# Gate and up tiles in two token halves: paired products of 128 columns for three pairs, in place of one widened product for two

### What does this kernel compute?

```python
    mixed = (gate_a * y_a + gate_b * y_b) @ w_out[l]
    h = h + rms_norm(mixed, mix_post_g[l])
    u = rms_norm(h, ffn_pre_g[l])
    gt, up = jnp.split(u @ w_ffn_in[l], 2, axis=-1)
    h = h + rms_norm((jax.nn.silu(gt) * up) @ w_ffn_out[l], ffn_post_g[l])
    ...
    # second layer: gate = causal 3-tap convolution of u @ w_gate, then gelu; times u @ w_up; then w_down
```

### What was edited?

`SPLIT_TILES` goes from 2 to 3, so three pairs of gate and up tiles in each of the two feed-forward layers are taken in halves. Each half now takes three products of 128 columns per k (high by high, high by low, low by high). A gate tile and its up tile share one bank: the gate in columns 0 to 255, the up tile in 256 to 511, one accumulation group over both, so the gate is read only when the up tile is done. The addition of bank halves on VectorE is gone. All weaves and the choice of the engines that make the weight units are replaced.

```diff
-SPLIT_TILES = 2
+SPLIT_TILES = 3
...
-MADE = ("dpdpddvddvdqppdddvdddpdvpddpdpvddqppqdddpvqvdpvdpppddpqvdddvpvdpvdvqdpdpqpdddpdppdddvdddddqdddqd"
...
+MADE = ("dpdpddpddvdpdpqdvdqppdppqqdpddddddddvdqppppddvpvppqdppdpdddpddpqddvpppdpvpddpdddddvddvdddqddpddp"
...
-    "out1": "............bb.aa.b..aaaa.aa.b..abaaabb.b...",
+    "out1": ".............b.ba.aba.a.b..aaaab.ba.baaab.......",
...
-    "out2": "b.bbaa.b..aab..a..aaaaabaabb....",
+    "out2": "..bbba.ab.aa.a...aa.abbaa.aabb......",
...
+        PAIR = dict(u1="g1", u2="g2")
...
-                elif kind == "gemm0":
+                elif kind in ("gemm0", "gemm1"):
                     name, n = a
-                    src = SRC[name][0]
-                    b = bank(("gemm", name, n), RINGA[name])
-                    both = b.rearrange("p (a t) -> p a t", a=2)[:, :, 0:128]
+                    src, c, gate = SRC[name][0], int(kind == "gemm1"), ("gemm", PAIR.get(name, name), n)
+                    use = ("gemm", name, n)
+                    b = bank(use, RINGA[name]) if kind == "gemm0" and use == gate else banks.of(gate)
+                    t = slice(128 * c, 128 * c + 128)
+                    out = b[:, 256 * (use != gate):][:, t]
                     for k in range(8):
                         u, o = divmod(BLOCK_AT["gemm", name, n, 0, 8] + k, 8)
                         unit(u)
-                        e.wait_ge(*act.at((src, "h", k, 0)))
-                        e.wait_ge(*dve.at((src, "l", k, 0)))
-                        e.matmul(both, whi(u, o), OPERAND[src][:, k, :, 0:128], start=k == 0, stop=False)
-                elif kind == "gemm1":
...
-                        e.matmul(both, whi(u, o), OPERAND[src][:, k, :, 128:256], start=False, stop=False)
-                        m = e.matmul(b[:, 0:256], wlo(u, o), operand(src, k, 0), start=False, stop=k == 7)
-                        names = ([("used", u)] if o == 7 else []) + ([use] if k == 7 else [])
+                        e.wait_ge(*act.at((src, "h", k, c)))
+                        e.wait_ge(*dve.at((src, "l", k, c)))
+                        m = three(out, whi(u, o), wlo(u, o), operand(src, k, 0)[:, t], operand(src, k, 1)[:, t],
+                                  k == 0 and c == 0 and use == gate, k == 7 and c == 1 and use != gate)
+                        names = ([("used", u)] if o == 7 and c else []) + ([use] if k == 7 and c else [])
...
-                        if i < SPLIT_TILES:
-                            e.wait_ge(*dve.at(("folded", "g1", i)))
-                            e.activation(s0, s0, ACT.Silu).then_inc(*act.up(("gated", name, i)))
...
+                        e.wait_ge(*pe.at(("gemm", "u1" if i < SPLIT_TILES else "g1", i)))
+                        e.activation(s0, banks.of(("gemm", "g1", i))[:, 0:256], ACT.Silu).then_inc(*act.up(("gated", name, i)))
...
-                    if fold:
-                        folded(s1, up).then_inc(*dve.up(("folded", *up[1:])))
-                        banks.ended(up, dve.now())
-                        e.wait_ge(*dve.now())
                     e.wait_ge(*act.at(("gated", name, i)))
-                    e.tensor_tensor(s1, s0, s1 if fold else banks.of(up)[:, 0:256], ALU.mult).then_inc(*dve.up(("prod", name, i)))
+                    e.tensor_tensor(s1, s0, banks.of(held)[:, 256 * paired:256 * paired + 256], ALU.mult).then_inc(*dve.up(("prod", name, i)))
```

More of the change, by code:

```diff
@@ L405 @@
 KORD2 = [2, 3, 4, 5, 6, 7, 0, 1]
-MADE = ("dpdpddvddvdqppdddvdddpdvpddpdpvddqppqdddpvqvdpvdpppddpqvdddvpvdpvdvqdpdpqpdddpdppdddvdddddqdddqd"
-        "pdppdddpdddddddpddpddpqpdddddppvqvpvvdvddpddpppddvdqdpdpvpdpvpddqddddvvddppppppppvddddddddpqdddq"
-        "dpppddvddpdpddddvddqddpddppdvpdpddvpvddvdppppppvdpdppdpddvvpdddpqpddpvdddpqvddvpdvvddd")
+MADE = ("dpdpddpddvdpdpqdvdqppdppqqdpddddddddvdqppppddvpvppqdppdpdddpddpqddvpppdpvpddpdddddvddvdddqddpddp"
+        "dpdddddpvdppvvqddpddqddqddddddvdvddddddddppdvddpvddpdppvpddppvddpddvdddvpddpqddpppppdvddqddddppd"
+        "pdppqvvdpdddvdppppddddpppvdpdvvvpqpdddvdpdppvddvpqdvpvqdppddpdpvdppdvppqddvddqddqppdvd")
 MIX = {
[L410 to L413, removed]
-    "out1": "............bb.aa.b..aaaa.aa.b..abaaabb.b...",
-    "ffn1": "..aa.a.a....bb....aab...a.a..b.a.a..a..a............",
-    "maps": "........cae..ce.ab.gcdeggf.agbd.fadgf.e.fha.acbg.dabefdcbhhehcc.if.dfife..hcabehgabg.mdii.lei.ea"
-            "jbldc.cioh.hjedcdkmomknbb.komlqdnbpcinjlnjiqkmnopljkoeiqkp.qiq.opimp.q.",
-    "out2": "b.bbaa.b..aab..a..aaaaabaabb....",
-    "ffn2": ".a.a.a.a",
+    "scan": ".a.bc.cab..ac.bba..c..abbcc...ba.cb....b.b.c..bb.c.c.b.b.cca..bbc.c..acbd.c.dc.bd.fec...ffef..fe"
+            ".ff..f",
+    "latent": "...a.......a..a...........a..b.eb....fef.dead..gbghbh....h.e..hf..d.gcic...digf.......c..c...i.."
+            "i",
+    "out1": ".............b.ba.aba.a.b..aaaab.ba.baaab.......",
+    "ffn1": "...aa.aa...bb...a.....aaabb.a...a.a.a...............",
+    "maps": ".....c.ca....ed.b..dfefabge.cdagfc.cgcgedecfdagfbagfdeec.hi.dab.hi.bibehdhcc.jeh.gfiebgf.a.kjihb"
+            "a.milmh.okdhaj.nom.na.mmbidkobbenqjjpclqdlqkknnoopepcllqiiq.pip.iqo.mk.",
+    "out2": "..bbba.ab.aa.a...aa.abbaa.aabb......",
+    "ffn2": "a.a.a..a",
 }
@@ L1436, in scalar @@
                         e.wait_ge(*dve.at(("hidden", name, i - 4)))
-                        if i < SPLIT_TILES:
-                            e.wait_ge(*dve.at(("folded", "g1", i)))
-                            e.activation(s0, s0, ACT.Silu).then_inc(*act.up(("gated", name, i)))
[L1440 to L1443, removed]
+                        e.wait_ge(*pe.at(("gemm", "u1" if i < SPLIT_TILES else "g1", i)))
+                        e.activation(s0, banks.of(("gemm", "g1", i))[:, 0:256], ACT.Silu).then_inc(*act.up(("gated", name, i)))
+                        banks.ended(("gemm", "g1", i), act.now())
                     else:
@@ L1523, in vector @@
         def vector(e):
-            def folded(out, use):
-                b = banks.of(use)
-                return e.tensor_reduce(out, b.rearrange("p (a t) -> p t a", a=2), AX.X, ALU.add)
             e.memset(rf(R2[:, 0:512]), 1.0).then_inc(*dve.up("unread"))
@@ L1875, in vector @@
                     up = ("gemm", "u1" if name == "ffn1" else "u2", i)
[L1876 to L1881, removed]
+                    paired = i < SPLIT_TILES
+                    held = ("gemm", "g1" if name == "ffn1" else "g2", i) if paired else up
                     if name == "ffn2":
@@ L1885, in vector @@
                         cw = S_("conv_w").rearrange("p (i n) -> p i n", i=3)
-                        e.wait_ge(*pe.at(use))
-                        if fold:
-                            g = fa(10240 + 256 * (i % 2), 256)
-                            folded(g, use).then_inc(*dve.up(("folded", "g2", i)))
-                            banks.ended(use, dve.now())
-                            e.wait_ge(*dve.now())
+                        e.wait_ge(*pe.at(up if paired else use))
                         e.tensor_scalar(s0, g[:, 0:256], cw[:, 2, i:i + 1], sc("conv_b", i), ALU.mult, ALU.add).then_inc(*dve.up())
@@ L1898, in vector @@
                                                ALU.add).then_inc(*dve.up(("conv", i)))
-                        if not fold:
-                            banks.ended(use, dve.now())
+                        banks.ended(use, dve.now())
                     e.wait_ge(*pe.at(up))
-                    if fold:
-                        folded(s1, up).then_inc(*dve.up(("folded", *up[1:])))
-                        banks.ended(up, dve.now())
-                        e.wait_ge(*dve.now())
                     e.wait_ge(*act.at(("gated", name, i)))
-                    e.tensor_tensor(s1, s0, s1 if fold else banks.of(up)[:, 0:256], ALU.mult).then_inc(*dve.up(("prod", name, i)))
-                    if not fold:
-                        banks.ended(up, dve.now())
+                    e.tensor_tensor(s1, s0, banks.of(held)[:, 256 * paired:256 * paired + 256], ALU.mult).then_inc(*dve.up(("prod", name, i)))
+                    banks.ended(held, dve.now())
                     e.wait_ge(*act.at((src, "h", i)))
```

### What did one profiled run look like?

One profiled execution on the slowest core, in us unless ns is written; L12 is line 12 of the kernel. 1 busy time (PEld: TensorE's weight loads), 2 busy tenths in 40 slices (PEclk: granted clock), 3 DMA queues, 4 the chain that ended last, 5 costly groups with the idle time before them and its releaser, 6 DMA issues.

```text
span 966.5 us, 16793 instructions
## 1 busy us (share of the span) xinstructions
PE 946.3 (98%) x6854; PEld 881.4 (91%) x6854; DVE 624.3 (65%) x1147; ACT 434.9 (45%) x824; POOL 277.3 (29%) x142
## 2 busy tenths in 40 slices
PE   8999999999999989999999999999899999999997
PEld 8879999979999979999999789998799999999996
DVE  5634976557654778534634656686787868765774
ACT  6334123564443475443243735776734343433232
POOL 3202041141023304143134276420142241733210
PEclk9999999999999999999999999999999999999999
DMA  8534323333233546545545444312545555555521
GB/s 304 191 131 178 127 88 132 120 120 132 88 132 132 195 176 218 218 174 200 193 175 178 171 142 175 121 59 100 190 155 196 200 179 212 178 214 179 197 104 43
DMA packets 23499, 155.07 MB, mean 160 GB/s; under 512 B 2672, under 2 KB 3440, under 8 KB 5760
## 3 DMA queue, kind: packets, MB, share of 16 engines
q1 hardware_dynamic: 22704, 151.85, 43.7%
q0 software_dynamic: 576, 2.10, 0.6%
q10 hardware_dynamic: 144, 0.07, 0.0%
HBM read 152.42 MB, written 1.05 MB: 159 GB/s over the span
## 4 chain that ended last, share of the span: by engine, by line
PE 91%; DVE 4%; ACT 3%; issue 1%; DMA 1%; SPq 0%; DVEq 0%; ACTq 0%
PE pb L501 89%; PE pb L504 2%; DVE FA L510 1%; ACT FA L507 1%; ACT R L507 1%; DVE wl L510 1%; DMA sm<-in_sm 1%; ACT wh L507 1%; DVE X L516 1%; DVE R L510 0%; ACT L507 0%; SPq L537 0%; DVE FA L513 0%; DVE wh L525 0%; DVE CQ L510 0%
## 5 line engine op out<-in xcount | busy, mean ns | idle before, releaser
L501 PE MATMUL pb<-R,wh 128*128 128x256 f32 (+1 forms) x3056 | 561.9, 285 | 6.5 <-DVE st L513 2.4
L501 PEld LDWEIGHTS pb<-R,wh 128*128 128x128 f32 x3056 | 477.2, 190 | 16.3 <-ACT FA L507 4.7
L501 PE MATMUL pb<-R,wl 128*128 128x256 f32 (+1 forms) x1528 | 429.3, 282 | 0.0
L510 POOL TENSOR_TENSOR wl<-raw,wh 128x1024 fp32r<-128x1024 f32 (+1 forms) x100 | 245.0, 2457 | 633.8 <-ACT wh L507 473.7
L510 DVE TENSOR_TENSOR wl<-raw,wh 128x1024 fp32r<-128x1024 f32 (+1 forms) x180 | 240.9, 1353 | 108.7 <-ACT wh L507 107.3
L501 PEld LDWEIGHTS pb<-R,wl 128*128 128x128 f32 x1528 | 290.9, 190 | 0.0
L507 ACT ACTIVATE wh<-raw 128x1024 fp32r<-128x1024 f32 (+1 forms) x222 | 227.3, 1046 | 104.0 <-PE pb L501 103.6
L501 PE MATMUL pb<-wh,R 128*128 128x512 f32 (+2 forms) x724 | 234.8, 389 | 3.9 <-DVE FA L525 1.4
L501 PEld LDWEIGHTS pb<-wh,R 128*128 128x128 f32 (+1 forms) x724 | 134.4, 186 | 35.7 <-ACT wh L507 1.8
L501 PE MATMUL pb<-wl,R 128*128 128x512 f32 (+2 forms) x372 | 144.2, 388 | 0.0
L507 ACT ACTIVATE FA<-pb 128x256 f32<-128x256 f32 (+7 forms) x151 | 64.9, 443 | 127.9 <-PE pb L501 117.0
(11 more groups left out here) (115 smaller groups left out, 512.9 us busy)
## 6 DMA issues: line engine op xcount, KB each, us to landing
raw<-in_w SPq DMA_DIRECT2D x138, 1024.0 KB, 4.8
X<-in_x SPq DMA_DIRECT2D x2, 512.0 KB, 4.3
raw<-in_w SPq DMA_DIRECT2D x2, 512.0 KB, 6.7
post<-in_ffn_post SPq DMA_DIRECT2D x2, 512.0 KB, 4.7
post<-in_w POOLq DMA_DIRECT2D x2, 512.0 KB, 4.7
FA<-in_w POOLq DMA_DIRECT2D x2, 512.0 KB, 4.8
out<-X SPq DMA_DIRECT2D x4, 256.0 KB, 2.0
cst<-in_cst SPq DMA_DIRECT2D x1, 799.0 KB, 12.8
```

Of the source, the lines that this page charges most:

```text
L501: return self.real.matmul(*a, **k) if self.real else self
L510: return self.real.tensor_tensor(*a, **k) if self.real else self
```

### How long did it take before?

| | |
|---|---|
| time, median of 3 runs | 968.42 us (967.01 to 968.63) |
| the profiled execution's own time, and its span | 968.4 us, 966.5 us |
| busy share of the span | PE 98%, PEld 91%, VectorE 65%, ScalarE 45%, GpSimd 29% |
| chain that ended last, by engine | PE 91%, VectorE 4%, ScalarE 3% |
| three products of 256 columns (128 x 128 weights) in the steady stretch at 396 us, start to start | 0.36 us |
| granted TensorE clock at 500 to 520 us; at 355 to 360 us; at 688 to 694 us | 1.00; 0.74; 0.83 |

### What was expected?

The prediction took TensorE to bound the kernel almost everywhere (98% busy). From 968 us it added 29 us for narrower products and took off 10 us for waits and slow clock, giving 987 us, range 976 to 995.

### What happened to the run time?

Run time went up by 2.1%.

The changed kernel takes 987.75 us (median of 4 runs, 987.38 to 989.11) against 967.74 us before (4 runs): the ratio is 1.0209, 95% interval 1.0191 to 1.0227. It is slower by 20 us, 2.1%, well clear of the noise.

What follows compares the result with a forecast made beforehand.

Steps and rivals of the forecast that it cites:

- the load sets the price: Split tiles: a 128-column product costs about 0.11 us, its weight load about 108 ns, hardly less than one twice as wide.
- the waits and the half clock behind them: Heads of both feed-forward layers: better filling wins some 5 us a layer, 10 us in all.
- The prediction's own items: Feed-forward heads: TensorE waits 2.4 us (first), about 2.5 us (second); about half clock afterwards, worth nearly 2 us each.
- The fill before the second half of the tokens: Feed-forward heads: work before the second half comes to 15.8 us where some 9 us are open, so waits vanish.
- +29: Twelve split tiles over both layers: each grows by 2.4 us, from 2.9 to 5.3 us, +29 us together.
- the placement: New weaves throughout the kernel: may give or take 2 to 3 us, not counted in the sum.
- What VectorE was spared: Additions taken from VectorE are off the path; no term for them in the sum.

### Why was the prediction right?

**The main cause.** The kernel went from 967.74 to 987.75 us because narrow products cost as much as wide ones. In the two heads of the feed-forward layers twelve gate and up tiles went from 24 products of 256 token columns to 48 products of 128, and a product costs the load of its 128 weight columns, whether it streams 128 tokens or 64. The changed kernel starts them every 0.112 us (90 products in 10.05 us); the wide ones of before start every 0.119 us (in the steady stretch; 0.113 near the end of the head, 48 products from 379.42 to 384.86 us). A tile so costs 5.38 us in place of 2.86, twelve tiles 30.2 us more.

**Load, not width.** The prediction inferred that the load sets the price, about 0.11 us, from plain loads and from products of other operands, and it holds for these fp32r products. With only 64 token columns in most of the products of the split tiles, three of them still started every 0.33 us while the clock was full. With only 64 weight columns and all 128 token columns they started every 0.060 us, and the whole kernel took 966.5 us, 21 us less; this also rules out that narrow products run at half rate per column, as 128 columns would then take 0.107 us. A load of 64 columns is 55 ns shorter than one of 128 (135 against 190 ns). The Trainium skill, "TensorE: Matmul & The Clock Gate", section "LDWEIGHTS (loading the stationary operand)", gives a load as its columns over 1.2, in ns, 107 for 128 columns; the 0.112 us measured here agree with it within 5 ns. The same page of the Trainium skill, section "Back-to-back issue gap", has about 81 ns for a product of 128 columns in a sustained stream; these fp32r products took 112, and the measurement decides.

**What was given back.** The prediction took about 10 us for the waits and the half clock behind them. From the first split product to the end of the tenth tile, the kernel before took 34.63 and 34.02 us, of which ten tiles and eight transposes are 29.4 us at full pace (240 x 0.119 + 8 x 0.11): 5.2 and 4.6 us were lost, 9.8 us together. This is a difference of estimates, good to about 1 us, as the wide products start 0.113 to 0.120 us apart by the place. In the changed kernel the same stretches take 44.27 us each, and its products alone, at full pace, are 44.6 (288 x 0.112 + 96 x 0.119 + 8 x 0.11): nothing is left of the waits, and the granted clock is 1.00 where it was 0.74. So the gain was real and was paid for three times over: +30.2 - 9.8 = +20.4 us, and the traces show +19.9 in these stretches.

**Where the 10 us came from, in part by luck.** The prediction's own items, two waits of 2.4 and 2.5 us and nearly 2 us of slow clock after each, come to just under 9, and it rounded them up. The traces of the kernel before show 4.4 us of waits inside the heads (2.41 and 2.02) and 3.4 us at a clock of 0.50 in each head, which cost half of that, 1.7 us each: 7.8 us. The other 2 us are a source that the prediction did not name: at the start of each head the old form had one product of 0.12 us for each part of the tokens, and VectorE finished these parts some 0.26 us apart, so 9 products took 2.07 us at full clock, about 1 us too many a head. Three narrow products for each part fill that gap. The fill before the second half of the tokens was forecast at 15.8 us, six tile halves; the changed kernel puts five there, 13.59 us. That the sum came within 1 us of the measured time is closer than its terms were: +29 was 30.2, and the placement, left out of the sum, was -0.7.

**The third pair.** It has no share in the gain. With the new form but two pairs, as before, the kernel took 979.97 us, 1.15% more than before; its first half already offered work for four tiles x 2.69 us = 10.8 us where some 9 us were open, and its heads took 39.8 us, of which its products at full pace are 39.5 (192 x 0.112 + 144 x 0.119 + 8 x 0.11): the waits were gone already. The third pair then adds 4.45 us a head for two tiles more in the dear form.

**The placement.** The prediction left 2 to 3 us either way for the new weaves. In the changed kernel no more shows: all that lies outside the two heads comes to -0.7 us, and its heads are accounted for by their products. As a side matter in itself it was underrated, though: the new makers of the weight units and the new weaves, all but those of the two heads, put on the kernel before, cost 7.3 us (median 976.13 against 968.85), and of the 8.0 us by which its span grew 6.1 lie in the heads, where one wait on a unit made by GpSimd was 4.05 us long. So the small estimate held for makers and weaves that were chosen together; for a mixture of old and new it would have been well off.

**What VectorE was spared**, 29.6 us of busy time, shows in no stretch as a gain, as forecast: TensorE was at 98% before and after, and the head times are explained without it. No run tests it alone.

### What carries over to other kernels?

Before a product is cut into narrower ones, compare its start-to-start time with the time of its weight load: here a product of 128 columns cost 0.112 us and one of 256 cost 0.119, so halving the width nearly doubled the price of a token. Filling a wait pays only up to the length of the wait: 10 us of waits, slow clock and slow start were bought with 30 us of products. A table of which engine makes what belongs to the order of work that it was chosen for, as the 7.3 us lost by mixing old and new show; judge them together, and cut both traces at the same landmarks to see where a placement costs.

### What was not expected of the hardware?

With most products of the split tiles at 64 token columns and full weight loads, TensorE did not wait in the heads after its first product, and yet its granted clock fell to 0.50 (1.2 GHz) 4.6 us after they began in the first layer and 3.1 us in the second, and stayed there for 58 and 61 us; a product then took 0.213 us, wide or narrow. The kernel took 1044.42 us; 563 products took 119 us at the low clock where 63 would have done at 0.112 us each, and these 56 us are nearly the whole distance to the changed kernel (57). With 128 token columns, or with 64 weight columns and 128 token columns, the clock stayed at 1.00 in these stretches. A slow clock so came not only after a wait of TensorE; in this one run, in both layers, it came in a stream of short products under full loads. The Trainium skill, "TensorE: Matmul & The Clock Gate", section "What's actually happening", says that "the default state is throttled, and activity releases the throttle"; this run bears it out in part only: the clock was 1.00 again at 416 us, after products of 256 columns had followed, but TensorE had worked without a wait all the time that it stood at 0.50. What in such a stream keeps the clock low was not taken further.
